# Fourier sums over 42 columns by pair symmetry, and a new order of TensorE's work between the K and O projections, in an eight-core mLSTM and Fourier layer

### Which function is being tuned?

```python
proj = h @ p['w_in'][l]
q, k, v, o, gt, uf, ga, gb = jnp.split(proj, SPLITS, axis=-1)
...                                    # bidirectional mLSTM over q, k, v, gates -> hn
y_a = (hn * sigmoid(o)) @ w_branch_a
y_b = fourier_fn(uf) @ w_branch_b
merged = sigmoid(ga) * y_a + sigmoid(gb) * y_b
out = merged @ w_out                   # then LayerNorm, SwiGLU FFN, LayerNorm

def fourier_grid(u):                   # latent: rows x 64 columns, 4 groups of 256 channels
    ug = u.astype(jnp.float32).reshape(B, rows, GRID_W, N_FGROUPS, DG)
    return jnp.fft.fftn(ug, axes=(1, 2, 4), norm='ortho').real.reshape(B, S, DF)
# context: the same over (positions, channels)
```

### Which lines change?

Each core owns tokens in mirrored pairs, so the token sums are formed for 33 latent and 9 context columns (42 in place of 80, for cosines and sines each). The channel transform makes two cosine products and one sine product for half of the channels, of 4·42 = 168 columns each; ScalarE copies the sine product with both signs, and VectorE adds and subtracts to get `zT`. The rows of `w_branch_b` are put in the matching order on the host. On TensorE the score blocks, the transposes of the scans and the selection move from behind the `o` units to behind `o` unit 0; unit 0 of `ga` moves ahead of the `wb` units. mod2 units stand in the stream from the fourth q unit on, and VectorE does two ahead of the scans, in place of five behind them; the others move later. ScalarE's sigmoid of `o` moves behind the exponentials of w, and VectorE's product with `gain` behind seven mod2 units.

```diff
-STREAM += [("q", i) for i in range(4)] + [("wkT", i) for i in range(4)]
-among([("o", i) for i in range(8)], {0: 0, 1: 1, 3: 2, 5: 3, 7: 4})
-STREAM += [("mod2", 5)]
-among([("wf", i) for i in range(4)], {0: 6, 1: 7, 3: 8})
-among([("wb", i) for i in range(4)], {1: 9, 3: 10})
-among([("ga", i) for i in range(4)], {0: 11, 2: 12})
+among([("q", i) for i in range(4)] + [("wkT", i) for i in range(4)] + [("o", 0)], {3: 0, 4: 1, 5: 2, 8: 3})
+among([("o", i) for i in range(1, 8)], {0: 4, 2: 5, 4: 6, 6: 7})
+among([("wf", i) for i in range(4)], {0: 8, 2: 9})
+among([("ga", 0)] + [("wb", i) for i in range(4)], {2: 10})
+among([("ga", i) for i in range(1, 4)], {1: 11})
...
-among(MIXED, {1: 13})
-among([("gb", i) for i in range(4)] + [("wa", i) for i in range(KD)], {1: 14, 5: 15})
+among(MIXED, {3: 12})
+among([("gb", i) for i in range(4)] + [("wa", i) for i in range(KD)], {1: 13, 3: 14, 4: 15})
...
-TABLES = {"ident": P, "e_l": LT * 2 * TL, "e_c": 2 * TC, ..., "chan": 2 * 2 * DG}
+TABLES = {"ident": P, "e_l": LT * 2 * UL, "e_c": 2 * UC, ..., "chan": 2 * 3 * P}
...
 # TensorE
-            for i in range(2 * H):
-                if i == 0:
-                    pe.wait_ge(u_read, 5)
-                two_tiles("o", i, half(BANK_O, i), lambda k: wide(ho, k))
+            pe.wait_ge(u_read, 5)
+            two_tiles("o", 0, half(BANK_O, 0), lambda k: wide(ho, k))
             pe.wait_ge(u_read, 8)
             for s in range(2):
                 scores(s).then_inc(s_done, 1)
             pe.wait_ge(rows_ok, 3)
-            pe.wait_ge(og_read, 4)
...
+            for i in range(1, 2 * H):
+                if i == 2:
+                    broadcasts()
...
+                two_tiles("o", i, half(BANK_O, i), lambda k: wide(ho, k))
+            pe.wait_ge(og_read, 2)
             pe.wait_ge(xe_ok, 1)
+            for i in range(4):
+                two_tiles("wf", i, half((5, 2), i), lambda k: wide(xe, k))
...
-            for n in range(KD):
-                if n == 2:
-                    den_sums()
-                g, c = divmod(n, 2)
-                ins = wide_group(tile_out(n // 4, n % 4),
-                            [(chan[:, k, f, c * P:(c + 1) * P], wide(uf, 2 * (2 * g + k) + f))
-                             for k in range(2) for f in range(2)])
-            pe.wait_ge(z_read, 2)
+            group(z_out(1, 0), [(chan[:, k, 2, :], ufg[:, :, k, 1, :]) for k in range(2)]).then_inc(z_done, 1)
+            for b in range(2):
+                ins = group(z_out(0, b), [(chan[:, k, b, :], ufg[:, :, k, 0, :]) for k in range(2)])
+            ins.then_inc(z_done, 1)
+            den_sums()
+            pe.wait_ge(enm_ok, 2)
+            pe.wait_ge(m_ok, 1)
+            two_tiles("ga", 0, half((7, 0), 0), lambda k: wide(ho, k))
+            pe.wait_ge(zdft_ok, 1)
             for i in range(4):
                 two_tiles("wb", i, half((2, 3), i), lambda k: wide(zT, k))
...
 # ScalarE
-            for h in range(H):
-                act.wait_ge(unit_done, USED["o", 2 * h + 1])
-                A(og[:, KV * h:KV * (h + 1), :], tiles(BANK_O[h], KV), ACT.Sigmoid).then_inc(og_read, 1)
...
+            for h in range(H):          # behind the exponentials of w
+                act.wait_ge(unit_done, USED["o", 2 * h + 1])
+                A(og[:, KV * h:KV * (h + 1), :], tiles(BANK_O[h], KV), ACT.Sigmoid).then_inc(og_read, 1)
+            for b, sign in enumerate((1.0, -1.0)):
+                A(qz[:, b, :, :].rearrange("p g u -> p (g u)"), psum[:, 1, 0:NG * UN], ACT.Copy, scale=sign).then_inc(qz_ok, 1)
...
 # VectorE
+            mod_units(0, 2)             # ahead of the scans
...
-            mod_units(0, 5)
-            v.wait_ge(og_read, H)
-            chain(V.tensor_tensor(og[:], og[:], gain.unsqueeze(2).broadcast_to([P, H * KV, T]), ALU.mult))
...
-            mod_units(8, 10)
+            mod_units(5, 7)
+            v.wait_ge(og_read, H)
+            chain(V.tensor_tensor(og[:], og[:], gain.unsqueeze(2).broadcast_to([P, H * KV, T]), ALU.mult))
+            mod_units(7, 10)
...
+            v.wait_ge(z_done, 2)
+            v.wait_ge(qz_ok, 2)
+            for g in range(2):
+                n = (TL, TC)[g] // 2
+                for side, op in enumerate((ALU.add, ALU.subtract)):
+                    at_t, at_u = (0, TL)[g] + side * n, (0, UL)[g] + side
+                    ins = V.tensor_tensor(z_by_side[:, :, :, at_t:at_t + n], p_by_side[:, :, :, at_u:at_u + n],
+                                          qz[:, :, :, at_u:at_u + n], op)
+            ins.then_inc(zdft_ok, 1)
             chain(V.reciprocal(rec[:], den[:]))
...
 # host
+def own_tokens(core):
...                                     # pairs t, -t of the grid, and of the context
+    own = [np.concatenate([u[:-1], minus[u[1:]]]) for u, minus in zip(cols, (minus_l, minus_c))]
+    return own, cols
```

More of the change, by code:

```diff
@@ L69 @@
 DH = 2 * H
+UL, UC = TL // 2 + 1, TC // 2 + 1
+UN = UL + UC
 MOD1 = 8
 STREAM = [("mod", i) for i in range(MOD1)]
-STREAM += [("q", i) for i in range(4)] + [("wkT", i) for i in range(4)]
 def among(names, mods):
@@ L106 @@
     COUNT[_name] = COUNT.get(_name, 0) + 1
-TABLES = {"ident": P, "e_l": LT * 2 * TL, "e_c": 2 * TC, "blk": 2 * DH, "mask_l": LT * 2 * TL, "mask_c": 2 * TC,
-          "esel": ST * NSEL, "chan": 2 * 2 * DG}
+TABLES = {"ident": P, "e_l": LT * 2 * UL, "e_c": 2 * UC, "blk": 2 * DH, "mask_l": LT * 2 * TL, "mask_c": 2 * TC,
+          "esel": ST * NSEL, "chan": 2 * 3 * P}
 SMALLS = {"gsel": P, "cT": KD * 2, "bmod": NMOD, "gw": KD * 16, "gbias": 1, "m0row": 1, "m0b": DH, "nT": DH * KQ,
@@ L143, in build @@
         table_at0 = top[0]
-        table_sb = keep("table_sb", [P, table_w])
+        table_sb = keep("table_sb", [P, max(table_w, P + 2 * D)])
         small_sb = keep("small_sb", [P, small_w])
@@ L153, in build @@
         e_c = tab("e_c")
-        chan = tab("chan").rearrange("p (k f c) -> p k f c", k=2, f=2)
+        chan = tab("chan").rearrange("p (k f c) -> p k f c", k=2, f=3)
         cT = sml("cT").rearrange("p (k g) -> p k g", g=2)
@@ L179, in build @@
         xe_at = top[0]
-        xe = keep("xe", [P, KD, 2, T])
+        xe = at("xe", [P, KD, 2, UN], [xe_at])
+        top[0] += 4 * KD * 2 * T
         rows_at = top[0]
@@ L209, in build @@
         xo = at("xo", [P, KD, T], c_early)
-        xe_tmp = at("xe_tmp", [P, 2, T], c_early)
-        erow = at("erow", [P, 2, T], c_early)
+        xe_tmp = at("xe_tmp", [P, 2, UN], c_early)
+        erow = at("erow", [P, 2, UN], c_early)
         c2 = at("c2", [33, D], c_early)
@@ L239, in build @@
         c_hl = [hl_at]
-        uf = at("uf", [P, KD, 2, T], c_hl)
+        uf = at("uf", [P, KD, 2, UN], c_hl)
+        qz = at("qz", [P, 2, NG, UN], c_hl)
+        c_hl = [hl_at + 4 * KD * 2 * T]
         zT = at("zT", [P, KD, T], c_hl)
@@ L268, in build @@
         c_w = [w_at]
-        modj = [at("modj0", [P, D], [pc_at]), at("modj1", [P, D], c_q)]
+        modj = [at("modj0", [P, D], [og_at]), at("modj1", [P, D], [pc_at]), at("modj2", [P, D], c_q)]
         assert c_q[0] <= ut_at + 4 * KD * H * T
@@ L338, in build @@
             sem(n) for n in ("den_part_done", "den_part_ok", "prow_part_done", "prow_part_ok"))
-        uf_read, z_done, z_read, yb_read = sem("uf_read"), sem("z_done"), sem("z_read"), sem("yb_read")
+        uf_read, z_done, qz_ok, zdft_ok, yb_read = (sem(n) for n in ("uf_read", "z_done", "qz_ok", "zdft_ok", "yb_read"))
         prow_done, prow_ok, px_done, px_read, ph_ok = (
@@ L358, in build @@
         BANK_POS = (0, 1, 2)
-        BANK_O = (4, 5, 3, 2)
+        BANK_O = (5, 2, 4, 3)
         BANK_PX = (4, 5, 0, 1, 2, 3, 4, 5)
@@ L363, in build @@
         own = (slice(0, TL), slice(TL, T))
+        ucol = (slice(0, UL), slice(UL, UN))
         parts_of = lambda n: [slice(r * 512, (r + 1) * 512) for r in range(4)] if n == len(SPLIT) - 1 else [slice(0, UW)]
@@ L397, in _ @@
             first_ffn = UNIT["ffn_in", 0]
-            load_units(16, UNIT["o", 7])
+            load_units(16, UNIT["wkT", 3])
             sp.dma_start(table_sb[:, rows_end_at:table_w], tables[:, rows_end_at:table_w]).then_inc(tables_in, 16)
-            load_units(UNIT["o", 7], len(STREAM))
+            load_units(UNIT["wkT", 3], len(STREAM))
             for half in range(2):
@@ L434, in wide @@
                 flat = buf[:].rearrange(f"p {' '.join(dims)} -> p ({' '.join(dims)})")
-                return flat[:, i * T:min(i * T + TP, flat.shape[1])]
+                n = 2 * UN if buf is xe else T
+                return flat[:, i * n:min(i * n + TP, flat.shape[1])]
             def tile_out(bank, n):
@@ L469, in _ @@
                 ins.then_inc(xT_done, 1)
-            lat2 = lambda ap: ap.rearrange("p (f t) -> p f t", f=2)[:, :, 0:TL]
-            ctx2 = lambda ap: ap.rearrange("p (f t) -> p f t", f=2)[:, :, TL:T]
+            lat2 = lambda ap: ap.rearrange("p (f t) -> p f t", f=2)[:, :, ucol[0]]
+            ctx2 = lambda ap: ap.rearrange("p (f t) -> p f t", f=2)[:, :, ucol[1]]
```

(158 more changed lines are left out.)

### What does the profiler show before the change?

How to read it: one execution, slowest core, us unless ns; L and a number is a source line. 1 busy time by engine, 2 the same in 40 slices (tenths; PEclk the granted TensorE clock), 3 DMA queues, 4 the chain that set the end, 5 groups by cost and what they waited for, 6 DMA issues and landing times.

```text
span 419.0 us, 6003 instructions; the slowest of 8 cores (413.4 to 419.8 us)
## 1 busy us (share of the span) xinstructions
PE 388.8 (93%) x2491; PEld 312.4 (75%) x2491; DVE 284.4 (68%) x398; ACT 161.2 (38%) x210; POOL 35.5 (8%) x59
## 2 busy tenths in 40 slices
PE   4968699999799999999999999999999989999992
PEld 2835598999789988989976679999675556665551
DVE  1000500699259979999976967714998999887885
ACT  3500304600010470035434640003567767776660
POOL 0000496000000000000000000000000900000000
PEclk9997699999699999999999999999999999999998
DMA  7999999999999998793799999999999999999931
GB/s 196 326 325 332 329 331 333 337 334 333 340 332 336 344 335 286 219 321 127 217 312 341 344 342 336 320 344 331 303 340 325 305 347 315 340 350 330 336 153 31
DMA packets 18719, 127.60 MB, mean 305 GB/s; under 512 B 2226, under 2 KB 2386, under 8 KB 3940
## 3 DMA queue, kind: packets, MB, share of 16 engines
q1 hardware_dynamic: 17908, 124.39, 89.0%
q0 software_dynamic: 784, 2.84, 2.4%
HBM read 126.34 MB, written 0.87 MB: 304 GB/s over the span
## 4 chain that ended last, share of the span: by engine, by line
PE 64%; DMA 17%; DVE 10%; ACT 3%; issue 2%; SPq 2%; DVEq 0%; ACTq 0%
PE psum L443 29%; PE psum L421 9%; PE psum L666 8%; PE psum L668 8%; PE psum L667 8%; DMA ring<-in_w_mod 7%; DMA ring<-in_w_ffn_out 5%; DMA ring<-in_w_o 4%; DVE ring_lo L1300 3%; ACT w_hi L938 1%; SPq L385 1%; DVE row L1124 1%; SPq L393 1%; DVE modj L1063 1%; PE psum L519 0%
## 5 line engine op out<-in xcount | busy, mean ns | idle before, releaser
L1300 DVE TENSOR_TENSOR ring_lo<-ring,w_hi 128x2048 fp32r<-128x2048 f32 (+1 forms) x40 | 88.3, 2219 | 20.2 <-ACT w_hi L938 18.7
L938 ACT ACTIVATE w_hi<-ring 128x2048 fp32r<-128x2048 f32 (+1 forms) x40 | 71.2, 1788 | 56.6 <-PE psum L443 23.5
L443 PE MATMUL psum<-ho,ring 128*128 128x112 f32 (+1 forms) x640 | 77.4, 285 | 5.0 <-DMA ring<-in_w_o 2.5
L443 PEld LDWEIGHTS psum<-ho,ring 128*128 128x128 f32 x640 | 76.7, 202 | 5.8 <-DMA ring<-in_w_o 2.9
L1063 DVE SCALAR_TENSOR_TENSOR modj<-ring,crow 128x1024 f32<-128x1024 f32 x32 | 39.0, 1218 | 8.3 <-DMA ring<-in_w_mod 8.2
L1063 DVE SCALAR_TENSOR_TENSOR ring<-ring,crow 128x1024 f32<-128x1024 f32 x32 | 39.0, 1218 | 0.0
L666 PE MATMUL psum<-w_hi,h_hi 128*80 128x512 f32 x88 | 35.1, 399 | 1.3 <-DVE ring_lo L1300 1.3
L668 PE MATMUL psum<-w_hi,h_lo 128*80 128x512 f32 x88 | 34.8, 395 | 0.0
L667 PE MATMUL psum<-ring_lo,h_hi 128*80 128x512 f32 x88 | 34.7, 394 | 0.0
L1238 DVE TENSOR_TENSOR ring_lo<-ring,v_hi 128x2048 fp32r<-128x2048 f32 x12 | 27.3, 2283 | 7.4 <-ACT v_hi L917 7.4
L443 PE MATMUL psum<-hm,ring 128*128 128x112 f32 (+1 forms) x256 | 28.8, 275 | 0.0
(11 more groups left out here) (256 smaller groups left out, 586.0 us busy)
## 6 DMA issues: line engine op xcount, KB each, us to landing
ring<-in_w_mod SPq DMA_DIRECT2D x24, 1024.0 KB, 20.6
ring<-in_w_ffn_in SPq DMA_DIRECT2D x22, 1024.0 KB, 20.8
ring<-in_w_ffn_out SPq DMA_DIRECT2D x11, 1024.0 KB, 22.2
ring<-in_w_o SPq DMA_DIRECT2D x8, 1024.0 KB, 20.9
ring<-in_w_wv SPq DMA_DIRECT2D x8, 1024.0 KB, 11.7
ring<-in_w_wa SPq DMA_DIRECT2D x8, 1024.0 KB, 15.8
ring<-in_w_q SPq DMA_DIRECT2D x4, 1024.0 KB, 32.3
ring<-in_w_wkT SPq DMA_DIRECT2D x4, 1024.0 KB, 30.8
```

Source lines behind the costliest of these rows:

```text
L443: ins = mm(out[:, 0:x.shape[1]], w, x, start=n == 0, stop=n == len(pairs) - 1)
L938: A(w_hi[n % NS][:, cols], ring[:, u % RING, cols], ACT.Copy).then_inc(hi_ok, 1)
L1300: V.tensor_tensor(ring_lo[:, slot, cols], ring[:, slot, cols], w_hi[n % NS][:, cols].bitcast(F32), ALU.subtract).then_inc(lo_ok, 1)
```

### What were the times without the change?

| | before |
|---|---|
| time, median of 3 | 423.86 us (422.96 to 424.44) |
| the profiled execution's own time | 421.87 us |
| its span on the slowest core (core 4) | 419.8 us (cores 413.4 to 419.8) |
| TensorE busy | 387.1 us (92%) |
| VectorE busy | 284.3 us (68%) |
| ScalarE busy | 161.2 us (38%) |
| DMA | 127.60 MB, mean 304 GB/s |
| chain that ended last | PE 57%, DMA 24%, DVE 10%, ACT 4% |

### What happened to the run time?

New time over old: 0.988, so faster.

The changed kernel takes 418.24 us (median), the kernel before on the same chip 423.17 us: a ratio of 0.988, 95% interval 0.985 to 0.991. That is 4.9 us less, where 9.5 us were forecast, and 418.24 lies in the stated range of 408.5 to 420.5. On another chip the same pair took 415.2 and 418.3 us, 0.991 (0.988 to 0.995). Executions in which a die ran at a lower clock than the other are left out of all times here, which leaves two of the six of the second experiment.

What follows compares the result with a forecast made beforehand. The weight stream was taken to set the end, with TensorE setting when its slots come free. Savings of 4.4, 2.2 and 3.9 us, together 10.5, less 1 for new waits, gave about 9.5 us: 423.9 to 414.0 us, range 408.5 to 420.5.

Steps and rivals of the forecast that it cites:

- TensorE holds the weight ring, so its time in the middle is what counts: Mid-kernel: TensorE, busy without a gap, holds the ring full and sets when slots of the weight stream come free.
- The sum for it, 10.5 us less 1 for new waits: TensorE ahead of MIXED: transform 4.4, wf 2.2 and o-unit waits 3.9 us, less 1 for waits, about 9.5 us gained.
- The channel transform was to save 4.4 us: Channel transform on TensorE: some 8 us become 12 records of 168 columns at 299 ns, 3.6 us.
- The wf matmuls were to save 2.2 us: wf matmuls on TensorE: from 160 to 112 columns, 128 records fall from 299 to about 282 ns.
- the 3.9 us of waiting for o units: TensorE's waits at the end of the 21.4 us load in the chain: score blocks fill them, saving 3.9 us.
- the new waits ahead of wf and wb: VectorE between transform and wb, partly covered by ga unit 0, and o's sigmoid ahead of wf: 1 us taken off.
- What TensorE arrives earlier at the MIXED units should come through to the end: From MIXED on: the stream runs without a pause until about 400 us, so TensorE's earlier arrival should reach the end.
- A gap of the stream that closes gives its time back: Windows from 160, 170 and 190 us: 13.6 us of lost loading, the most this stretch can give back.
- The new dependence of wb on VectorE: Risk at wb: full VectorE late for zT sums and later mod2 units; some 12 us of waits give 426 us.

Runs made afterwards that it cites:

- the second experiment: The kernel before, with its mod2 unit 13 moved to the late place in MIXED, against the kernel before: ratio 1.013 (1.010 to 1.015), 5.4 us more.

### Why was the prediction only half right?

The forecast was 9.5 us less, and the kernel takes 4.9 us less (423.2 to 418.2). The main cause that it isn't more: one mod2 unit (a 1 MB modulation unit that VectorE alone reads) was moved to a later place in the MIXED stretch (the v and C units in split precision), behind the sixth of its 12 units. TensorE waits 3.5 us for VectorE there on every core, runs at half clock for a while after it, and MIXED takes 44.1 us in place of 38.9. With that unit three MIXED units earlier and nothing else altered, the kernel took 410.4 us beside 415.2 us for the changed kernel on the same chip, 4.7 us less.

- **TensorE holds the weight ring, so its time in the middle is what counts: right.** From the first q matmul to the first MIXED matmul it took 158.8 us before and 150.1 after (medians of the cores), 8.7 us less, where 9.5 were forecast. The hole in loading at 190 us went (37 to 346 GB/s).
- **The sum for it, 10.5 us less 1 for new waits: near in size, in part by luck, since its terms missed both ways.** The channel transform was to save 4.4 us and saved 5.5 (7.5 to 2.0 us busy, where some 8 us had been read for the old ones from rows that overlap): the new matmuls were priced at 299 ns each, the mean duration of a record, while such records overlap (12 of 314 ns are busy for 2.0 us). The wf matmuls were to save 2.2 us and saved 3.1 (17.8 to 14.7 us busy for 128 records, 139 to 115 ns each): the forecast took the fall of the mean duration (299 to 276 ns in the traces, 8%), but the price fell by 17%. The waits were over-sized: the 3.9 us of waiting for o units was one core's, and the median was 1.5. All waits of TensorE in this stretch fell from 2.0 us to 1.4 (medians), since waits for wkT and wf units came in place of those for o units. So 5.5, 3.1 and 0.6 make 9.2 us, of which 8.7 were measured; the new waits ahead of wf and wb, for which 1 us was taken off, did not come. The rest of half a microsecond stays unassigned.
- **"What TensorE arrives earlier at the MIXED units should come through to the end": the step that failed.** The forecast took the stretches behind as unchanged and looked at VectorE only up to MIXED. Yet the diff moves a unit of work there. For the first head TensorE has 24 matmuls of 0.23 us for each v unit, 5.6 us, and VectorE only 2.2 us of rounding rest, so a mod2 unit of 4.6 us fits in. From the second head on a unit is 12 matmuls, 2.8 us, against the same 2.2 us; 0.6 us is spare, with three buffers to run ahead. The kernel before had both of its units in the first head; the changed kernel has its second in the second head, and the rounding rest of the seventh unit stands behind it. When the second unit of the kernel before was moved to the late place, with all else as before, that kernel got the same 3.5 us wait and took 1.3% longer, 5.4 us. With the stall taken out of the changed kernel, it was 7.1 and 7.9 us faster than the kernel before on two chips: then most of the 8.7 us does come through.
- **The half clock.** Behind the wait 7 or 8 matmuls come 0.43 us apart in place of 0.23 on seven of the cores, 1.4 to 1.5 us on top of the 3.5; on core 3 it is 13 of them and 2.6 us. The Trainium skill, "TensorE: Matmul & The Clock Gate", section "HAM oscillation — how this bites in real kernels", describes this penalty behind waits between groups of matmuls. The trace of the changed kernel agrees: the granted clock of the 10 us from 224 us is 0.66 on core 3, and 1.00 in the 10 us ahead of it. The penalty doesn't always come: with the old kernel's unit moved late, and with the third mod2 unit taken earlier, one core each had the same 3.5 us wait and went on at full clock (MIXED 42.8 and 42.7 us).
- **A gap of the stream that closes gives its time back: only in part.** Up to 13.6 us were said to be there. VectorE now reads the third mod2 unit only behind its 11.8 us wait for transposes, so its slot comes free late and loading stands still at 100 us (92 GB/s over 10 us on core 3). That hole cost little: TensorE waited for wf units 0 to 1.7 us behind it, and 410.4 us were reached with the hole in place. Taking the unit earlier shrank it by only 0.7 to 0.8 us' worth of loading and gained nothing, so its exact price stays open.
- **The new dependence of wb on VectorE was named as the risk, and is one: the changed kernel pays nothing for it.** No core waits at wb. With the smaller Fourier sums alone, in the old order, TensorE waited 5.3 to 7.0 us there and the kernel was slower than before, 421.9 us beside 418.0. The risk had named late mod2 units too, but as holders of ring slots; what cost time was a rounding rest that stands behind one. What covers it is the new order: ga unit 0, 3.7 us on TensorE, stands ahead of wb, and VectorE is through its ten mod2 units sooner, since two of them are done ahead of the scans. It has `zT` ready 6.0 us after the transform's start, in the old order 8.5 to 10.0. The margin is small: `zT` is ready 0.4 us before the first wb matmul. Which of the two does more was not tried, nor was the new order without the smaller sums. By busy times the saved work is the sums' (5.5 and 3.1 us), and what the order does is to keep it from being lost.

Of the 8.7 us, 5.2 are lost in MIXED, which leaves 3.5; the measured 4.9 us on the first chip and 3.2 us on another lie about it.

### What carries over to other kernels?

When a change moves filler work of one engine, price each new place by itself: the spare time per step there is the consumer's time less the engine's own, and a filler larger than what the buffers hold stalls the consumer once, and most often costs the slower clock after it. The share of the span says nothing on that: VectorE is busy 69% of it, and was 68% before. The Trainium skill, "Perfetto Trace Analysis", section "Optimization Strategy", says that the most-contended engine can change between regimes of one kernel. In this trace MIXED has two such stretches: TensorE has more to do per unit than VectorE in both (5.6 and 2.8 us against 2.2), but a filler of 4.6 us is hidden only in the first. And a saving on one engine that goes over one that is full at that place needs other work put into the gap, or it can turn into a loss.

### What did the runs show of the hardware that was not expected?

- The same kernel differs between chips by more than this change gains: the kernel before took 423.2 us on the first and 418.0 and 418.3 us on the two others. The granted clocks do not show it: 0.977 and 0.978 for the two dies in the profiled execution on the first chip, and mostly 0.977 to 0.984 by core on the second. The cause stays open. Only ratios, or runs of one chip, compare.
- A single wait of 3.5 us of TensorE has three prices: of 30 cores looked at in four profiled executions, 18 had 6 to 8 matmuls at half pace behind it (1.2 to 1.5 us), 10 had 12 to 14 (2.4 to 2.8 us), and two none at all. By the median core of the changed kernel the loss of 5.2 us is half as large again as the wait.
- The mean duration of a matmul record is no price: 128 records of 160 columns with a mean of 299 ns are busy for 17.8 us, 139 ns each, and 128 of 112 or 84 columns with a mean of 276 ns for 14.7 us, 115 ns each.
